# The gated product of the SwiGLU layers goes to an SBUF buffer instead of back to PSUM

## The chip, the cores and the metric

One core of one Trainium2 chip runs the whole program. The metric is the device time of one execution in microseconds (us). The engines are named as in the profile: PE is TensorE, DVE is VectorE, ACT is ScalarE, POOL is GpSimd, SP is SyncE (it only issues loads here).

## The reference, cut to what matters

Two request groups (1024 and 256 tokens, together 1280 rows of 1024 features) go through two layers. Each layer is a mixer (latent attention beside a spatial gating unit) and then a SwiGLU network with an inner width of 2816. Only the SwiGLU part is touched:

```python
D_FF = 2816
h = _rmsnorm(x, g_pre_ffn[l]) * (1 + sc2) + sh2
f = (jax.nn.silu(h @ w_gate[l]) * (h @ w_up[l])) @ w_down[l]
x = x + ga2 * _rmsnorm(f, g_post_ffn[l])
```

All of it is float32.

## The kernel before, in words

**Splitting.** A float32 matrix product is made of three matmuls on split operands: every operand is a high part (rounded to the type fp32r) and a low part (what the rounding left), and the products low x high, high x low and high x high are summed in PSUM (lines L595 to L597). So every operand needs two elementwise operations before TensorE can use it. For the weights GpSimd does this: each piece (128 partitions x 1024 values, 512 KB) is copied to `w_hi` (L580) and then `w_lo = raw - w_hi` (L582). For the activations ScalarE writes the high part and VectorE the low part.

**The SwiGLU loop.** The 1280 tokens are done in two halves of 640, for two layers, so there are four passes ("halves" below). A pass walks over 22 tiles of 128 inner features, `j` = 0 to 21. For each tile TensorE computes gate and up, each as two chunks `c` of 320 tokens, in four PSUM banks: gate in banks 0 and 1, up in banks 2 and 3 (24 matmuls for each chunk). Then, for each chunk:

1. ScalarE takes SiLU of the gate chunk into the SBUF tile `stage` (`silu_chunk`, L1271).
2. VectorE multiplies the up chunk in PSUM by `stage`, and writes the product back to the same PSUM bank (`gated_product`, L1667). Semaphore `s_a32`.
3. ScalarE copies the product from PSUM to the high part of a ring of four slots in `ht_hi` (`gated_chunk`, L1278). Semaphore `s_ah`.
4. VectorE computes the low part, PSUM minus high part, into `ht_lo` (`gated_low`, L1673). Semaphore `s_al`.

TensorE may write the up bank of the next tile once `s_al` says that step 4 of this tile's chunk is done.

**The down product.** Two tiles make a pair `m` = 0 to 10. TensorE's order is: gate and up of tile 2m, `down(m - 1)`, gate and up of tile 2m + 1, and at the end of the pass `down(10)`. A down product has ten parts (5 token tiles x 2 column halves of 512), six matmuls each, and they alternate between only two PSUM banks, 4 and 5. Part `n` waits until VectorE has added part `n - 2` to `tokm` (`add_down`, L1683, or L1686 for the first pair; semaphore `s_acc`). `down(m)` also waits by `s_al` for the low parts of its pair.

**VectorE's order** is that of its program: for each tile product, low part, product, low part (chunk 0, then chunk 1), and in each even tile with m > 0 the ten additions of the down product behind them. In the second half of a layer the normalization and residual work of finished tokens (L1321, L1378, L1380, L1401) stands between them for tiles 1 to 5, and in some tiles the split of the next rows (L1357, L1358).

**GpSimd's order** is that of the weight pieces: gate and up of tile `j`, then the down rows of tile `j`. Gate and up of tile `j + 2` may overwrite those of tile `j` once both up chunks of tile `j` are computed (`pool.wait_ge(s_u, 2 * (tile_no(l, 0, b) - 1))`), so GpSimd starts a new pair of pieces at the moment at which the up product of a tile ends. Between the two operations of one piece it waits on a semaphore of its own.

`o_low` is a small SBUF tile of the attention part (ScalarE writes it, VectorE reads it), in use before and after the SwiGLU loops only.

Of the kernel before, what the change touches and what calls it, by code (L numbers as in the profile page):

```python
# [18 lines left out]
F32 = mybir.dt.float32  # L19
F32R = mybir.dt.float32r  # L20
ALU = mybir.AluOpType
# [3 lines left out]
P = 128  # L25
# [8 lines left out]
def trunk_program(nc, a, y_prompt, y_sample):  # L34
# [41 lines left out]
    with ctx:  # L76
        ctx.enter_context(nc.allow_non_contiguous_dma(reason="columns of gains, modulation and spatial bias, one element per partition"))

        def sb(name, shape, dt=F32):
            return ctx.enter_context(nc.sbuf_tensor(name, shape, dt))  # L80
# [12 lines left out]
        x_old = sb("x_old", [P, 2, HB])  # L93
        stage = sb("stage", [P, D])
        tbank = sb("tbank", [P, 2, HB])
        o_low = sb("o_low", [P, 2, VD])
        sgu_row = sb("sgu_row", [P, DB])
        squares = sb("squares", [P, 2, HB], mybir.dt.bfloat16)
        v_smp = sb("v_smp", [P, TS, P], F32R)
# [2 lines left out]
        sin_t = sb("sin_t", [P, TP, HR])  # L102
        cols = sb("cols", [P, 78])
        stat = sb("stat", [P, 64])
        ps = ctx.enter_context(nc.psum_tensor("ps", [P, 8, HB], F32))
        psf = ps[:, :, :].rearrange("p b n -> p (b n)")

# [478 lines left out]
        def _(pe):  # L586
# [36 lines left out]
            for l in range(L):  # L623
# [210 lines left out]
                for half in range(2):  # L834
                    if half:
                        for gi in range(2):
                            for k in range(KT):
                                if k not in EARLY_K:
                                    transpose_ffn(("ffn", l, 1, gi, k))
                    else:  # L840

                        for t in (NT - 2, NT - 1):
                            for c in range(2):
                                after_reader(pe, ("outp", l, t, c))
                    pe.wait_ge(s_ht, ht_count("ffn", l, half))
                    tok0 = half * HTOK

                    def gate_up(j):
                        jj = tile_no(l, half, j)
                        for i, (name, done, read) in enumerate((("w_gate", s_g, s_sil), ("w_up", s_u, s_al))):  # L850
                            pe.wait_ge(s_w, last_piece[(l, name, half * FT + j)])
                            for c in range(2):
                                if jj:
                                    pe.wait_ge(read, 2 * (jj - 1) + c + 1)
                                for k in range(KT):
                                    rhs = [h[:, k, tok0 + c * 320:tok0 + (c + 1) * 320] for h in (ht_hi, ht_lo)]
                                    ins = product(ps[:, 2 * i + c, 0:320], [x[:, k, :] for x in w_gu(j, i)], rhs, k == 0, k == KT - 1)
                                ins.then_inc(done, 1)

                    def down(m):  # L860
                        mm = pair_no(l, half, m)
                        pe.wait_ge(s_al, 2 * tile_no(l, half, 2 * m + 2))
                        pe.wait_ge(s_w, last_piece[(l, "w_down", half * FT + 2 * m + 1)])
                        for n in range(DPP):
                            t, c = divmod(n, 2)
                            if mm * DPP + n >= 2:
                                pe.wait_ge(s_acc, mm * DPP + n - 1)
                            for i in range(2):
                                act = [x[:, t * P:(t + 1) * P] for x in act_ring(half, (2 * m + i) % 4)]
                                ins = product(ps[:, 4 + n % 2, :], act, [x[:, c * HB:(c + 1) * HB] for x in w_dn(half * FT + 2 * m + i)], i == 0, i == 1)  # L870
                            ins.then_inc(s_dn, 1)

                    for m in range(PAIRS):
                        gate_up(2 * m)
                        if m:
                            down(m - 1)
                        gate_up(2 * m + 1)
                        for key in ahead(l, half, 2 * m + 1):
                            transpose_ffn(key)
                    down(PAIRS - 1)  # L880
# [3 lines left out]
        def _(act):  # L884
# [108 lines left out]
            for l in range(L):  # L993
# [261 lines left out]
                for half in range(2):  # L1255
                    if half:
                        for gi in range(2):
                            for k in range(KT):
                                if k not in EARLY_K:
                                    modulated_row_bank(("ffn", l, 1, gi, k))  # L1260
                        if l + 1 < L:
                            act.wait_ge(s_ht, ht_count("ffn", l, 1))
                            load_cols(l + 1, 0)
                            load_gains(l + 1)

                    def silu_chunk(j, c):
                        n = 2 * tile_no(l, half, j) + c
                        act.wait_ge(s_g, n + 1)
                        if n >= 2:
                            act.wait_ge(s_a32, n - 1)  # L1270
                        act.activation(stage[:, c * 320:(c + 1) * 320], ps[:, c, 0:320], ACT.Silu).then_inc(s_sil, 1)  # L1271

                    def gated_chunk(j, c):
                        n = 2 * tile_no(l, half, j) + c
                        act.wait_ge(s_a32, n + 1)
                        if c == 0 and j % 2 == 0 and j >= 4:
                            act.wait_ge(s_dn, DPP * (pair_no(l, half, j // 2) - 1))
                        act.activation(act_ring(half, j % 4)[0][:, c * 320:(c + 1) * 320], ps[:, 2 + c, 0:320], ACT.Copy).then_inc(s_ah, 1)  # L1278

                    for j in range(FT):  # L1280
                        if half == 1 and j == 0:
                            load_gate(l, 1, 0)
                        store_waiting()
                        for c in range(2):
                            silu_chunk(j, c)
                        for c in range(2):
                            gated_chunk(j, c)
                        if half == 1 and j == 0:
                            load_after_gate(l, 1, 0)
                        if half == 1 and 1 <= j <= HT_:  # L1290
                            residual(l, 1, j - 1)
                        for key in ahead(l, half, j):
                            if key[0] == "mix" and key[3] == EARLY_K[0]:
                                act.wait_ge(s_colr, 2 * l + 3)
                            modulated_row_bank(key)
                    if half:
                        for t in range(HT_, NT if l == L - 1 else HT_):
                            act.wait_ge(s_acc, DPP * (pair_no(l, 1, PAIRS) - 1) + 2 * (t - HT_ + 1))
                            residual(l, 1, t)
                            store_waiting()  # L1300
                    act.wait_ge(s_acc, DPP * pair_no(l, half, PAIRS))
# [4 lines left out]
        def _(dve):  # L1306
# [98 lines left out]
            for l in range(L):  # L1405
# [247 lines left out]
                for half in range(2):  # L1653
# [8 lines left out]
                    def gated_product(j, c):  # L1662
                        n = 2 * tile_no(l, half, j) + c
                        dve.wait_ge(s_u, n + 1)
                        dve.wait_ge(s_sil, n + 1)
                        up = ps[:, 2 + c, 0:320]
                        dve.tensor_tensor(up, up, stage[:, c * 320:(c + 1) * 320], ALU.mult).then_inc(s_a32, 1)  # L1667

                    def gated_low(j, c):
                        n = 2 * tile_no(l, half, j) + c  # L1670
                        dve.wait_ge(s_ah, n + 1)
                        hi, lo = (x[:, c * 320:(c + 1) * 320] for x in act_ring(half, j % 4))
                        dve.tensor_tensor(lo, ps[:, 2 + c, 0:320], hi.bitcast(F32), ALU.subtract).then_inc(s_al, 1)  # L1673

                    def add_down(m):
                        for n in range(DPP):
# [13 lines left out]
                    for m in range(PAIRS):  # L1690
                        for j in (2 * m, 2 * m + 1):
                            norm_waiting()
                            for c in range(2):
                                gated_product(j, c)
                                gated_low(j, c)
                            if j % 2 == 0 and m:
                                add_down(m - 1)
                            if half == 1 and j == 0:
                                form_gate(l, 1, 0)
                            if half == 1 and 1 <= j <= HT_:  # L1700
                                residual(l, 1, j - 1)
                                if l < L - 1:
                                    waiting.append((l, 1, j - 1))
                            for key in ahead(l, half, j):
                                split_row_bank(key)
# [37 lines left out]
```

## Time and profile before

| | |
|---|---|
| median of 3 runs | 3700.81 us (3690.44 to 3701.65) |
| the profiled execution | 3690.44 us |
| span of its trace, first to last instruction | 3688.6 us |
| mean granted TensorE clock | 0.958 |
| PE busy | 3356.2 us (91%) |
| DVE busy | 1583.4 us (43%) |
| ACT busy | 1031.6 us (28%) |
| POOL busy | 1396.3 us (38%) |

How to read it: times are those of one execution, taken by the profiler. Busy time counts only instructions that work on data. A granted clock of 1.00 is TensorE at 2.4 GHz, 0.50 is 1.2 GHz. An engine that is not the bottleneck loses nothing by its idle time, so the shares alone don't say what bounds the kernel. In the timelines below "idle before <-releaser" tells how long the engine had stood idle before the instruction, and on which instruction's result it had waited.

### The profile page before, as it was taken

To read this page: it belongs to the slowest core of one execution; us is meant where nothing else is said; L and a number is where in the kernel's file an instruction comes from. 1 tells how busy PE (TensorE), PEld (TensorE's weight loads), DVE (VectorE), ACT (ScalarE), POOL (GpSimd) and SP (SyncE) were. 2 spreads that over 40 slices of the span, in tenths; PEclk is the share of its full clock that TensorE was granted. 3 is DMA by queue.
4 is the path that set the end of the run, shared out by engine and by line. 5 is a ranking of instruction groups with operands and counts; after the bars stand their busy time and mean duration, and the time that the engine had idled before them with its cause. 6 is when DMAs were issued, how large, how long until landed. Compare 5 with 4: busy or idle time off the path is not lost. (4 is left out here: it accounts for less than half of the span.)

```text
span 3688.6 us, 48829 instructions
## 1 busy us (share of the span) xinstructions
PE 3356.2 (91%) x19532; PEld 3022.7 (82%) x19532; DVE 1583.4 (43%) x2807; ACT 1031.6 (28%) x2298; POOL 1396.3 (38%) x804
## 2 busy tenths in 40 slices
PE   5997888888999999899988978887999999999996
PEld 2987777767899998889988767776789999899996
DVE  3115777764333333433333146887333333352223
ACT  2323455553200101210014234777330011121001
POOL 2210577830544454445540302000045444455441
PEclk7998999989999999999999988998999999999998
DMA  6205554432322223322223134111232222233221
GB/s 209 69 20 151 144 157 134 147 100 75 123 78 75 69 80 80 110 80 76 79 68 102 57 113 136 26 38 55 81 120 75 75 75 69 86 120 92 80 75 63
DMA packets 397728, 337.90 MB, mean 92 GB/s; under 512 B 107192, under 2 KB 325000, under 8 KB 397504
## 3 DMA queue, kind: packets, MB, share of 16 engines
q1 hardware_dynamic: 249808, 233.18, 20.7%
q10 hardware_dynamic: 147696, 101.61, 9.4%
q8 instruction: 156, 2.56, 0.3%
q14 instruction: 68, 0.56, 0.0%
HBM read 282.87 MB, written 51.87 MB: 91 GB/s over the span
## 5 line engine op out<-in xcount | busy, mean ns | idle before, releaser
L580 POOL TENSOR_SCALAR w_hi<-raw 128x1024 fp32r<-128x1024 f32 (+2 forms) x400 | 438.1, 1095 | 2183.9 <-PE ps L597 2051.7
L582 POOL TENSOR_TENSOR w_lo<-raw,w_hi 128x1024 fp32r<-128x1024 f32 (+2 forms) x400 | 965.9, 2415 | 33.3
L595 PE MATMUL ps<-ht_lo,w_hi 128*128 128x320 f32 x2816 | 874.1, 310 | 4.9 <-DVE ht_lo L1358 3.0
L596 PE MATMUL ps<-ht_hi,w_lo 128*128 128x320 f32 x2816 | 872.4, 310 | 0.0
L597 PE MATMUL ps<-ht_hi,w_hi 128*128 128x320 f32 x2816 | 872.3, 310 | 0.0
L595 PE MATMUL ps<-w_lo,ht_hi 128*128 128x512 f32 (+2 forms) x2040 | 785.6, 385 | 60.4 <-DVE ht_lo L1358 22.5
L596 PE MATMUL ps<-w_hi,ht_lo 128*128 128x512 f32 (+2 forms) x2040 | 778.5, 382 | 0.0
L597 PE MATMUL ps<-w_hi,ht_hi 128*128 128x512 f32 (+2 forms) x2040 | 777.1, 381 | 0.0
L595 PEld LDWEIGHTS ps<-ht_lo,w_hi 128*128 128x128 f32 x2816 | 530.7, 188 | 8.1 <-DVE ht_lo L1358 3.8
L596 PEld LDWEIGHTS ps<-ht_hi,w_lo 128*128 128x128 f32 x2816 | 530.8, 188 | 1.6
L597 PEld LDWEIGHTS ps<-ht_hi,w_hi 128*128 128x128 f32 x2816 | 530.6, 188 | 0.0
L595 PEld LDWEIGHTS ps<-w_lo,ht_hi 128*128 128x128 f32 x2040 | 393.1, 193 | 130.9 <-DVE ht_lo L1358 24.1
L597 PEld LDWEIGHTS ps<-w_hi,ht_hi 128*128 128x128 f32 x2040 | 392.5, 192 | 65.5
L596 PEld LDWEIGHTS ps<-w_hi,ht_lo 128*128 128x128 f32 x2040 | 393.2, 193 | 61.7
L1667 DVE TENSOR_TENSOR ps<-ps,stage 128x320 f32<-128x320 f32 x176 | 87.8, 499 | 823.1 <-PE ps L597 814.5
L1683 DVE TENSOR_TENSOR tokm<-ps,tokm 128x512 f32<-128x512 f32 x400 | 275.8, 690 | 246.8 <-PE ps L597 246.8
L1271 ACT ACTIVATE stage<-ps 128x320 f32<-128x320 f32 x176 | 75.6, 437 | 924.6 <-PE ps L597 915.9
L1278 ACT ACTIVATE ht_hi<-ps 128x320 fp32r<-128x320 f32 x176 | 77.0, 438 | 560.7 <-DVE ps L1667 560.7
L606 PE MATMUL ps<-ident,tokm 128*128 128x128 f32 x580 | 107.4, 322 | 102.0 <-ACT tbank L935 47.5
L1547 DVE TENSOR_TENSOR ht_lo<-ps,ht_hi 128x512 fp32r<-128x512 f32 (+1 forms) x288 | 177.9, 653 | 37.8 <-ACT ht_hi L1148 36.6
L1536 DVE TENSOR_REDUCE stat<-ps 128x1 f32<-128x1024 f32 (+1 forms) x160 | 169.0, 1056 | 49.4 <-PE ps L597 49.0
L606 PEld LDWEIGHTS ps<-ident,tokm 128*128 128x128 f32 x580 | 78.9, 162 | 127.5 <-ACT tbank L935 36.9
(127 smaller groups left out, 3690.4 us busy)
## 6 DMA issues: line engine op xcount, KB each, us to landing
raw<-in_w_gate_dram SPq DMA_DIRECT2D x88, 512.0 KB, 3.8
raw<-in_w_up_dram SPq DMA_DIRECT2D x88, 512.0 KB, 3.8
raw<-in_w_down_dram SPq DMA_DIRECT2D x88, 512.0 KB, 3.5
raw<-in_w_mod_dram SPq DMA_DIRECT2D x80, 512.0 KB, 4.1
x_rows<-tokm ACTq DMA_DIRECT2D x30, 512.0 KB, 5.0
x_old<-x_rows ACTq DMA_DIRECT2D x30, 512.0 KB, 4.3
kv_rows<-stage ACTq DMA_DIRECT2D x20, 512.0 KB, 3.3
tokm<-kv_rows ACTq DMA_DIRECT2D x30, 320.0 KB, 4.2
```

What stands on the lines that cost most here:

```text
L580: pool.tensor_scalar(hi, r, 1.0, 0.0, ALU.mult, ALU.add).then_inc(s_whi, 1)
L582: pool.tensor_tensor(lo, r, hi.bitcast(F32), ALU.subtract).then_inc(s_w, 1)
L595: pe.matmul(out, lhs[0], rhs[1], start=first, stop=False)
L596: pe.matmul(out, lhs[1], rhs[0], start=False, stop=False)
L597: return pe.matmul(out, lhs[0], rhs[0], start=False, stop=last)
L606: ins = pe.transpose(ps[:, b, i * P:(i + 1) * P], src, ident[:, :])
L1271: act.activation(stage[:, c * 320:(c + 1) * 320], ps[:, c, 0:320], ACT.Silu).then_inc(s_sil, 1)
L1278: act.activation(act_ring(half, j % 4)[0][:, c * 320:(c + 1) * 320], ps[:, 2 + c, 0:320], ACT.Copy).then_inc(s_ah, 1)
L1536: link(dve.tensor_reduce(c, psf[:, (u % 2) * 1024:(u % 2) * 1024 + w], AX.X, ALU.max))
L1547: dve.tensor_tensor(lo, ps[:, 4 + c, 0:w * P].rearrange("p (k q) -> p k q", q=P), hi.bitcast(F32), ALU.subtract).then_inc(s_ptl, 1)
L1667: dve.tensor_tensor(up, up, stage[:, c * 320:(c + 1) * 320], ALU.mult).then_inc(s_a32, 1)
L1683: dve.tensor_tensor(f, ps[:, 4 + n % 2, :], f, ALU.add).then_inc(s_acc, 1)
```

## The change

The product of step 2 goes to a new SBUF tile `gated32` (two chunks of 320 values), and steps 3 and 4 read it from there. TensorE's up chunk now waits for step 2 of the previous tile (`s_a32`) instead of step 4 (`s_al`). VectorE does both products of a tile first and then both low parts. The product of a chunk waits for the low part of the same chunk of the previous tile. `o_low` becomes a view into `gated32`.

```diff
-        o_low = sb("o_low", [P, 2, VD])
+        gated32 = sb("gated32", [P, 2, 320])
...
+        o_low = gated32[:, :, 0:VD]
...
                     def gate_up(j):
                         jj = tile_no(l, half, j)
-                        for i, (name, done, read) in enumerate((("w_gate", s_g, s_sil), ("w_up", s_u, s_al))):
+                        for i, (name, done, read) in enumerate((("w_gate", s_g, s_sil), ("w_up", s_u, s_a32))):
...
-                        act.activation(act_ring(half, j % 4)[0][:, c * 320:(c + 1) * 320], ps[:, 2 + c, 0:320], ACT.Copy).then_inc(s_ah, 1)
+                        act.activation(act_ring(half, j % 4)[0][:, c * 320:(c + 1) * 320], gated32[:, c, :], ACT.Copy).then_inc(s_ah, 1)
...
                         dve.wait_ge(s_sil, n + 1)
-                        up = ps[:, 2 + c, 0:320]
-                        dve.tensor_tensor(up, up, stage[:, c * 320:(c + 1) * 320], ALU.mult).then_inc(s_a32, 1)
+                        if n >= 2:
+                            dve.wait_ge(s_al, n - 1)
+                        dve.tensor_tensor(gated32[:, c, :], ps[:, 2 + c, 0:320], stage[:, c * 320:(c + 1) * 320], ALU.mult).then_inc(s_a32, 1)
...
-                        dve.tensor_tensor(lo, ps[:, 2 + c, 0:320], hi.bitcast(F32), ALU.subtract).then_inc(s_al, 1)
+                        dve.tensor_tensor(lo, gated32[:, c, :], hi.bitcast(F32), ALU.subtract).then_inc(s_al, 1)
...
                             for c in range(2):
                                 gated_product(j, c)
+                            for c in range(2):
                                 gated_low(j, c)
                             if j % 2 == 0 and m:
                                 add_down(m - 1)
```

## Rows read from the trace of the kernel before

**Rows 1.** Costliest groups: count | busy us, mean ns | idle before, releaser.
```profile
L595 PE MATMUL ps<-ht_lo,w_hi 128*128 128x320 f32 x2816 | 874.1, 310 | 4.9 <-DVE ht_lo L1358 3.0
L1667 DVE TENSOR_TENSOR ps<-ps,stage 128x320 f32<-128x320 f32 x176 | 87.8, 499 | 823.1 <-PE ps L597 814.5
```

**Rows 2.** TensorE's waits: us in total, times, longest us.
```profile
PE ps L595 <- DVE tokm L1683: 14.0, 4, 5.2
...
PE ps L595 <- DVE ht_lo L1673: 6.3, 4, 1.6
```

**Rows 3.** Timeline of VectorE, tile 18 of the first pass: start, duration (us).
```profile
1344.77 0.50 DVE L1667 TENSOR_TENSOR ps<-ps,stage 128x320 f32<-128x320 f32 x1 [2.03 <-PE ps L597]
1345.77 0.49 DVE L1673 TENSOR_TENSOR ht_lo<-ps,ht_hi 128x320 fp32r<-128x320 f32 x1 [0.51 <-ACT ht_hi L1278]
1346.18 0.68 DVE L1683 TENSOR_TENSOR tokm<-ps,tokm 128x512 f32<-128x512 f32 x1
```

**Rows 4.** Timeline of GpSimd in the same stretch.
```profile
1344.89 1.05 POOL L580 TENSOR_SCALAR w_hi<-raw 128x1024 fp32r<-128x1024 f32 x1 [3.51 <-PE ps L597]
1346.03 2.40 POOL L582 TENSOR_TENSOR w_lo<-raw,w_hi 128x1024 fp32r<-128x1024 f32 x1
```

**Rows 5.** Timeline of TensorE, same stretch: first matmuls of down parts 0 and 2.
```profile
1344.57 0.39 PE L595 MATMUL ps<-w_lo,ht_hi 128*128 128x512 f32 x1
...
1347.31 0.39 PE L595 MATMUL ps<-w_lo,ht_hi 128*128 128x512 f32 x1
```

**Rows 6.** Three lines of VectorE: ns min/median/max, first and last start.
```profile
L1380 DVE TENSOR_TENSOR tokm<-tokm,x_old x40: 1224/1226/3326, 836.0 to 3683.8; 128x1024 f32<-128x1024 f32 x40
...
L1439 DVE TENSOR_TENSOR ht_lo<-tokm,ht_hi x20: 674/679/2834, 284.1 to 2163.1; 128x512 fp32r<-128x512 f32 x20
...
L1547 DVE TENSOR_TENSOR ht_lo<-ps,ht_hi x288: 401/681/693, 402.3 to 2560.0; 128x512 fp32r<-128x512 f32 x128, 128x256 fp32r<-128x256 f32 x16
```

**Rows 7.** Timeline of VectorE, a residual in the second pass.
```profile
1553.34 1.45 DVE L1378 SCALAR_TENSOR_TENSOR tokm<-tokm,stat,gate_row 128x1024 f32<-128x1024 f32 x1
1554.82 3.32 DVE L1380 TENSOR_TENSOR tokm<-tokm,x_old 128x1024 f32<-128x1024 f32 x1
```

**Rows 8.** Timeline of GpSimd in that stretch.
```profile
1552.67 1.05 POOL L580 TENSOR_SCALAR w_hi<-raw 128x1024 fp32r<-128x1024 f32 x1 [12.79 <-PE ps L597]
1553.80 3.26 POOL L582 TENSOR_TENSOR w_lo<-raw,w_hi 128x1024 fp32r<-128x1024 f32 x1
```

**Rows 9.** Timeline of VectorE, eight like subtractions in a row (merged).
```profile
2150.05 8.98 DVE L1439 TENSOR_TENSOR ht_lo<-tokm,ht_hi 128x512 fp32r<-128x512 f32 x8
```

**Rows 10.** Timeline of GpSimd in that stretch.
```profile
2151.23 1.49 POOL L580 TENSOR_SCALAR w_hi<-raw 128x1024 fp32r<-128x1024 f32 x1
2152.81 2.66 POOL L582 TENSOR_TENSOR w_lo<-raw,w_hi 128x1024 fp32r<-128x1024 f32 x1
```

**Rows 11.** Timeline of TensorE: three matmuls that follow an idle time.
```profile
1415.80 0.51 PE L595 MATMUL ps<-w_lo,ht_hi 128*128 128x512 f32 x1 [1.59 <-DVE ht_lo L1673]
...
145.05 0.44 PE L595 MATMUL ps<-w_lo,ht_hi 128*128 128x384 f32 x1 [2.66 <-DVE ht_lo L1358]
...
122.09 0.44 PE L595 MATMUL ps<-w_lo,ht_hi 128*128 128x384 f32 x1 [3.12 <-DVE ht_lo L1358]
```

**Rows 12.** Windows behind the last two: stretch, length, busy (count) by engine, clock, DMA, GB/s.
```profile
124.00:126.00 2.00, 2.00 (x8) 2.00 (x7) 0.00 (x0) 0.00 (x0) 0.00 (x0) 0.50 0.04 8
...
147.00:149.00 2.00, 2.00 (x14) 2.00 (x13) 0.00 (x0) 0.00 (x0) 0.00 (x0) 1.00 0.04 8
```

**Rows 13.** Timeline of GpSimd: a narrower piece, tile 20 of the second pass.
```profile
1882.95 0.83 POOL L580 TENSOR_SCALAR w_hi<-raw 128x768 fp32r<-128x768 f32 x1 [3.51 <-PE ps L597]
1883.87 1.85 POOL L582 TENSOR_TENSOR w_lo<-raw,w_hi 128x768 fp32r<-128x768 f32 x1
```

**Rows 14.** Timelines of VectorE and GpSimd, tile 2 of the second pass.
```profile
1488.50 0.49 DVE L1667 TENSOR_TENSOR ps<-ps,stage 128x320 f32<-128x320 f32 x1
...
1488.17 2.35 POOL L582 TENSOR_TENSOR w_lo<-raw,w_hi 128x1024 fp32r<-128x1024 f32 x1
```

## The prediction

> **What bounds the kernel now.** I read the page first, then TensorE's waits, then the timelines of single tiles. In the SwiGLU loop TensorE is the bound. All 2816 first matmuls of gate and up parts together had 4.9 us of idle time before them, and the low part L1673 is not among what released them [rows 1]. It made TensorE wait only four times, 6.3 us in all, up to 1.6 us each [rows 2]: once at the end of each pass, where `down(10)` needs the last tile. Four more waits, 14.0 us with a longest of 5.2, are on an addition L1683 [rows 2]; two long ones of these, and one on L1686 like them, stand in tiles 2, 4 and 6 of the second pass.
>
> So the wait that the change relaxes (up bank free at `s_a32`, not `s_al`) holds nothing up. What matters is how late VectorE may be. In tile 18 of the first pass the second product starts at 1344.77, the second low part ends at 1346.26 and the first addition at 1346.86 [rows 3]. Down part 0 starts at 1344.57 and part 2, which needs that addition, at 1347.31 [rows 5]. The reader is to see a slack of 1347.31 - 1346.86 = 0.45 us. Whatever delays VectorE in an even tile by more than 0.45 us stops TensorE, and TensorE can't win it back.
>
> GpSimd starts `w_hi` at 1344.89, 0.12 us after the second product, and `w_lo` at 1346.03 [rows 4], because the same event releases both: the end of the up product. This is so in 36 of the 40 even tiles that have additions. The exceptions are tiles 2, 4 and 6 of the second pass (late, below) and tile 20 of the last pass, where no weights are left to split.
>
> **The change, part by part.**
>
> *Product to SBUF.* One SBUF input and one PSUM input as before, 499 ns [rows 1]; the writing side changes. L1673 (PSUM and SBUF in, SBUF out) is the same kind of operation, 0.49 us [rows 3], so nothing.
>
> *ScalarE reads SBUF.* The 0.51 us between product and low part is its copy [rows 3]. It is covered: in the new order the first low part comes 0.5 us after the second product began, when the first copy is long done, and the second copy runs beside the first low part. Bounds 0 and 0.1 us in each last tile; I take 0.
>
> *The new wait of the product on the low part of the previous tile.* VectorE runs in order, so it is fulfilled when reached. Behind it stand only VectorE's own instructions. Cost 0.
>
> *Order: both products, then both low parts.* Before, the first low part was done while TensorE computed the second up chunk. Now it stands behind the second product. If nothing interfered VectorE would still end at about the same time: product 0.50, low 0.49, low 0.49 = 1.48 us, against 0.50 + 0.51 + 0.49 = 1.50. But it moves to the moment at which GpSimd begins.
>
> *The low part reads two SBUF tiles.* This is what costs. In the length of an undisturbed instruction it changes nothing: 679 ns with both inputs in SBUF against 681 with one in PSUM, for 512 values [rows 6]. The Trainium skill ("VectorE: DVE Perf Modes", on the TRN2 errata) gives VectorE a fixed cost of 58 cycles from SBUF against 120 from PSUM. By it two low parts would be some 0.13 us shorter (estimate from that page), and 35 stalls 4.5 us less; the medians just named don't show it, so I leave it out.
>
> Under a running GpSimd instruction it is different. Maxima of 3326 against a median of 1226, and 2834 against 679, are found for the two-SBUF-input lines, while L1547 with one input in PSUM never passes 693 [rows 6]; L1673 is of that second kind today. A residual shows the order of events. `w_hi` runs until 1553.72 [rows 8]; L1378, issued at 1553.34, ends at 1554.79 [rows 7], 1.07 us after it. `w_lo`, issued at 1553.80, takes 3.26 instead of 2.40 [rows 4, 8] and ends at 1557.06, 2.27 after L1378 [rows 8]. L1380, issued at 1554.82, ends at 1558.14, 1.08 after `w_lo`; alone it takes 1.23 [rows 6, 7]. So each waits for the other's whole instruction, and one that waited ends its own length less 0.15 us after its release. By the rule alone, without the 0.15 us of overlap, three handovers would be 0.45 us later, and the sum below some 16 us more.
>
> Can VectorE do both low parts in one turn? Eight subtractions in a row with two SBUF inputs took 8.98 us, until 2159.03 [rows 9]. `w_lo` ended at 2155.47 after 2.66, `w_hi` before it took 1.49 [rows 10]: they were held up by 0.44 and 0.26 us, one subtraction each at most. The 3.56 us left after 2155.47 hold the other six. So the turns alternate, one instruction each.
>
> *Put into tile 18:* product ends at 1345.27. Low 0 waits for `w_hi` (to 1345.94) and ends 0.34 later, 1346.28. `w_lo` then runs 2.27, to 1348.55. Low 1 ends 0.34 later, 1348.89, against 1346.26: 2.63 late. The first addition, which began 0.08 before the low part's end [rows 3], runs 1348.81 to 1349.49. Part 2 starts then instead of at 1347.31: a stall of 2.2 us. The first matmul after a stall takes 0.51 instead of 0.39 [rows 5, 11], so 2.3 us. The additions behind it read one SBUF tile and PSUM, and keep up. Bounds: 0 (low 1 slips in ahead of `w_lo`) and 2.8 (low 0 loses its turn as well, 0.5 more). I take 2.3, as rows 7 to 10 are the same operations on the same engines.
>
> Sum:
> - 35 even tiles with full pieces: 35 x 2.3 = 80.5.
> - Tile 20 of the second pass, whose pieces are 0.83 and 1.85 us [rows 13]: `w_hi` ends 0.96 after the product's start, low 0 at 1.30, `w_lo` at 3.01, low 1 at 3.35, addition at 3.95, and part 2 was due at 2.54: 1.4 + 0.1 = 1.5.
> - Tiles 2, 4, 6 of the second pass: the second product starts at 1488.50 and its low part ended 1.49 later, at 1489.99; `w_lo` runs from 1488.17 [rows 14]. One low part must wait for it, so the last ends at 1491.2 or 1491.3. TensorE stands already: 3 x 1.4 = 4.2, with 0.1 for the residual chain ahead of it.
> - Last tiles of three passes (`down(10)` waits for the low parts; the fourth has no GpSimd work): 1.6 us now, later by 2.63, 2.63 and 1.86: 7.1.
> - Clock after these three, now stalls of 3.5 to 4.2 us. After an idle time of 3.12 us the granted clock was 0.50 and 8 matmuls ran in 2 us, after 2.66 us it stayed at 1.00 with 14 [rows 11, 12]. That loses 0.86 us in 2 us; some 3 us of it (estimate) are 1.3 each, 3 x 1.3 = 3.9.
> - Odd tiles: the low parts end 2.6 us late too, but the next product comes 72 matmuls later (two gate chunks and one up chunk), and `down` reads them after a whole further tile: 0. If that cover were gone, 2.2 us each.
> - Removed wait of TensorE: at most the 4.9 us of rows 1, none of it on L1673: 0.
>
> 80.5 + 1.5 + 4.2 + 7.1 + 3.9 = 97.2 us.
>
> **The rivals.**
>
> *A. The clock falls too.* A stall of 2.3 us lies below the 2.66 us at which the clock held, but near it, and one more half-clock stretch in each of 36 tiles adds up to 36 x 1.3 = 47 us: 3690.4 + 97 + 47 = 3835. For it: the small distance. Against it: TensorE is busy without a break for two tiles' 192 matmuls and eight down parts between two such stalls.
>
> *B. The low parts slip through (not slower).* If low 1 goes ahead of `w_lo`, it ends at about 1346.75, the addition at 1347.35, and part 2 starts at its time: 0.1 us x 36, and 0.5 in each of three last tiles, +5 us: 3695 to 3706. The point from which it decides is the slack of 0.45 us. Against it stand rows 9 and 10.
>
> *C. The relaxed wait brings something.* TensorE's 4.9 us of idle time before gate and up [rows 1], at most 0.1%, if VectorE is not held up at all: 3686 to 3696.
>
> **How the numbers follow.** The sum was made against the profiled execution: 3690.4 + 97.2 = 3788. Its time is the lowest of three, 10 us under the median of 3700.81, on which the same sum gives 3798. I take 3795, as two of the three lie up there. Chances: main forecast 0.72, A 0.14, B 0.08, C 0.02, something else that is slower 0.04. About 0.3% (11 us) is what a measurement of this kernel can tell from no change. Slower: 0.90. Same: 0.08. Faster: 0.02. The main forecast with stalls of 2.0 to 2.7 us spans 3778 to 3812. The range goes down to 3768 for stalls of 1.8 us and up to 3848, for A on the median; B and C stay outside.
>
> **What would show it.** Right: L1673's new line with durations between 0.5 and 2.9 us instead of a flat 0.49, the two of a tile at about 1.0 and 2.6; `w_lo` at up to 2.7; TensorE's waits on the addition L1683 at some 40 times and 85 us; DVE busy time up by some 84 tiles x 2.7 = 227 us; gate and up matmuls unchanged at 310 ns. Wrong: low parts flat at 0.49 (no shared resource for this shape), or `w_lo` starting after both low parts (B), or granted clock under 1.00 in the middle of the first pass (A). It would also be wrong if GpSimd's later turns delayed weights so that TensorE waited on L582, which it does not now in the loop.

## The result, and the profile of the kernel after

The change made the kernel slower: 3807.35 us (median of 4 runs, 3804.15 to 3820.03) against 3698.57 us for the kernel before (3690.44 to 3701.65). The ratio is 1.0295, with an interval from 1.0271 to 1.0320. Predicted were 3795 us and a range from 3768 to 3848. The span of the profiled execution rose from 3688.6 to 3804.7 us, by 116.1 us; DVE's busy time rose from 1583.4 to 1797.6 us.

The first view is the page's list of the costliest groups, kernel after (count | busy us, mean ns | idle before, releaser):

```profile
L596 PE MATMUL ps<-ht_lo,w_hi 128*128 128x320 f32 x2816 | 873.3, 310 | 4.9 <-DVE ht_lo L1359 3.0
...
L1669 DVE TENSOR_TENSOR gated<-ps,stage 128x320 f32<-128x320 f32 x176 | 86.0, 491 | 806.1 <-PE ps L598 797.1
...
L1675 DVE TENSOR_TENSOR ht_lo<-gated,ht_hi 128x320 fp32r<-128x320 f32 x176 | 316.2, 1834 | 1.0
L1279 ACT ACTIVATE ht_hi<-gated 128x320 fp32r<-128x320 f32 x176 | 82.8, 472 | 549.3 <-DVE gated L1669 549.3
```

The gate and up matmuls are as before, 310 ns, and the same 4.9 us of idle time stand ahead of them [rows 1]. The product takes 491 ns against 499 [rows 1]. The line that changed is the low part L1675: a mean of 1834 ns, where it took 0.49 us before [rows 3]. TensorE's waits (us in total, times, longest us) show where that arrives:

```profile
PE ps L596 <- DVE tokm L1685: 83.3, 37, 6.4
...
PE ps L596 <- DVE ht_lo L1675: 13.3, 4, 4.1
PE ps L596 <- DVE tokm L1688: 12.3, 4, 6.1
```

L1685 and L1688 are the additions of the down product, L1683 and L1686 of before. They had four waits with 14.0 us [rows 2] and the one of 4.93 us on L1686; now they have 41, 95.6 us in total. The wait on the low parts at the ends of the passes doubled, from 6.3 us [rows 2] to 13.3.

One even tile (tile 20 of the first pass) shows the mechanism. VectorE's timeline:

```profile
1412.70 0.49 DVE L1669 TENSOR_TENSOR gated<-ps,stage 128x320 f32<-128x320 f32 x1 [3.03 <-PE ps L598]
1413.11 1.11 DVE L1675 TENSOR_TENSOR ht_lo<-gated,ht_hi 128x320 fp32r<-128x320 f32 x1
1414.15 2.66 DVE L1675 TENSOR_TENSOR ht_lo<-gated,ht_hi 128x320 fp32r<-128x320 f32 x1
1416.73 1.27 DVE L1685 TENSOR_TENSOR tokm<-ps,tokm 128x512 f32<-128x512 f32 x2
```

GpSimd's in the same stretch:

```profile
1412.83 1.06 POOL L581 TENSOR_SCALAR w_hi<-raw 128x1024 fp32r<-128x1024 f32 x1 [3.13 <-PE ps L598]
1413.97 2.49 POOL L583 TENSOR_TENSOR w_lo<-raw,w_hi 128x1024 fp32r<-128x1024 f32 x1
```

And TensorE's, the first matmul of down part 2:

```profile
1417.46 0.50 PE L596 MATMUL ps<-w_lo,ht_hi 128*128 128x512 f32 x1 [2.05 <-DVE tokm L1685]
```

`w_hi` runs until 1413.89, and the first low part ends at 1414.22. `w_lo` runs until 1416.46, and the second low part ends at 1416.81. The addition follows, and TensorE begins part 2 at 1417.46, 4.76 us after the second product's start. Before it was 2.54 us (1347.31 - 1344.77 [rows 3, 5]), so part 2 starts 2.22 us late. The idle time of 2.05 us that the profile gives is 0.17 shorter: it counts from the end of the matmul ahead, and in this trace a matmul that doesn't wait starts 0.23 us after the one ahead, which takes 0.39. Each low part ends 0.33 or 0.35 us after the GpSimd instruction ahead of it: the two engines take turns, one whole instruction each. Before, `w_lo` overlapped the low part and the first addition [rows 3, 4], and neither was late. The Trainium skill ("SBUF — State Buffer", "Who interferes with whom") states this sharing for VectorE operations with two SBUF inputs, and this trace agrees: 1834 ns with two SBUF inputs, 0.49 us with one.

The stall stands in all 35 even tiles that the prediction counts, with 2.04 or 2.05 us of idle time each.

### The profile page after: what moved, and what is told of

Read it like the earlier page. It is cut to its first block and busy times, and to the rows that moved or that the text cites. A ratio compares the mean times of both kernels' runs of the same rounds, so it can differ in the third digit from the quotient of the medians.

```text
span 3804.7 us, 48831 instructions
## 1 busy us (share of the span) xinstructions
PE 3386.0 (89%) x19532; PEld 3033.0 (80%) x19532; DVE 1797.6 (47%) x2807; ACT 1038.8 (27%) x2298; POOL 1426.3 (37%) x804
## 5 line engine op out<-in xcount | busy, mean ns | idle before, releaser
L581 POOL TENSOR_SCALAR w_hi<-raw 128x1024 fp32r<-128x1024 f32 (+2 forms) x400 | 458.7, 1147 | 2270.2 <-PE ps L598 2135.0
L596 PE MATMUL ps<-w_lo,ht_hi 128*128 128x512 f32 (+2 forms) x2040 | 798.5, 391 | 145.8 <-DVE tokm L1685 83.3
L597 PE MATMUL ps<-w_hi,ht_lo 128*128 128x512 f32 (+2 forms) x2040 | 787.1, 386 | 0.0
L1669 DVE TENSOR_TENSOR gated<-ps,stage 128x320 f32<-128x320 f32 x176 | 86.0, 491 | 806.1 <-PE ps L598 797.1
L1685 DVE TENSOR_TENSOR tokm<-ps,tokm 128x512 f32<-128x512 f32 x400 | 272.6, 689 | 253.9 <-PE ps L598 253.9
L1675 DVE TENSOR_TENSOR ht_lo<-gated,ht_hi 128x320 fp32r<-128x320 f32 x176 | 316.2, 1834 | 1.0
L1279 ACT ACTIVATE ht_hi<-gated 128x320 fp32r<-128x320 f32 x176 | 82.8, 472 | 549.3 <-DVE gated L1669 549.3
```

What stands on the lines that cost most here:

```text
L581: pool.tensor_scalar(hi, r, 1.0, 0.0, ALU.mult, ALU.add).then_inc(s_whi, 1)
L596: pe.matmul(out, lhs[0], rhs[1], start=first, stop=False)
L597: pe.matmul(out, lhs[1], rhs[0], start=False, stop=False)
L1669: dve.tensor_tensor(gated32[:, c, :], ps[:, 2 + c, 0:320], stage[:, c * 320:(c + 1) * 320], ALU.mult).then_inc(s_a32, 1)
L1675: dve.tensor_tensor(lo, gated32[:, c, :], hi.bitcast(F32), ALU.subtract).then_inc(s_al, 1)
L1685: dve.tensor_tensor(f, ps[:, 4 + n % 2, :], f, ALU.add).then_inc(s_acc, 1)
```

## The experiments

Ratios are to the kernel before, timed on the same chip in the same job, with 95% intervals. The kernel each edit starts from is named.

### 1. Only the order of VectorE's operations

From the kernel before, with the product still going back to PSUM:

```diff
                             for c in range(2):
                                 gated_product(j, c)
+                            for c in range(2):
                                 gated_low(j, c)
```

> The kernel before with one part of the change: both products of a tile first, then both low parts, all still in PSUM. Theory (turns on the SBUF port shared with GpSimd, which only a low part with two SBUF inputs needs): every low part keeps 0.49 us, the second ends 1.5 us after the second product's start as before, no stall at down part 2, ratio 1.000 within 0.3%. Rival (the order itself costs, because the first low part now stands in front of the additions): the second low part ends 0.5 us later or more, part 2 stalls, up to 36 x 0.1 to 2.3 us, 3704 to 3790 us.

Measured: 3694.95 us against 3699.14, ratio 0.9991 [0.9980, 1.0003]. TensorE's wait on the addition:

```profile
PE ps L595 <- DVE tokm L1683: 12.3, 4, 4.2
```

Four waits, as before the change [rows 2]. The low parts (ns, min/median/max):

```profile
L1673 DVE TENSOR_TENSOR ht_lo<-ps,ht_hi x176: 478/486/494, 987.4 to 3649.2; 128x320 fp32r<-128x320 f32 x176
```

In the new order, but with one input in PSUM, none of the 176 is held up. In tiles 2, 4 and 6 of the second pass, where VectorE is late already, the order even helps: the stalls there are 3.94, 4.22 and 3.93 us, against 4.93, 5.21 and 4.93 before, because VectorE no longer waits 0.50 us for ScalarE's copy after each product.

### 2. Only the buffer

From the kernel after, with the old order:

```diff
                             for c in range(2):
                                 gated_product(j, c)
-                            for c in range(2):
                                 gated_low(j, c)
```

> The changed kernel with VectorE's old order (product, low part, product, low part); the low parts still read two SBUF tiles. Theory of turns: low part 0 runs before GpSimd starts and takes 0.49 us; low part 1 is issued 1.03 us after the second product's start, waits only for the end of w_hi (1.17) and ends at 1.51, ahead of w_lo (due at 1.26, pushed to 1.5). So no stall at part 2 in 36 tiles; in tiles 2, 4, 6 of the second pass 1.2 us each, about +4 us: 3700 to 3708, ratio 1.000 to 1.003. Rival (an SBUF source under a busy GpSimd is slow as such, whatever the order): most of the +109 us stays, above 3780 us.

Measured: 3705.06 us, ratio 1.0013 [1.0002, 1.0025]. VectorE's timeline at a second product:

```profile
1337.61 0.49 DVE L1669 TENSOR_TENSOR gated<-ps,stage 128x320 f32<-128x320 f32 x1 [2.00 <-PE ps L598]
1338.64 0.49 DVE L1675 TENSOR_TENSOR ht_lo<-gated,ht_hi 128x320 fp32r<-128x320 f32 x1 [0.54 <-ACT ht_hi L1279]
```

GpSimd's there:

```profile
1337.73 1.05 POOL L581 TENSOR_SCALAR w_hi<-raw 128x1024 fp32r<-128x1024 f32 x1 [10.52 <-PE ps L598]
1338.87 2.53 POOL L583 TENSOR_TENSOR w_lo<-raw,w_hi 128x1024 fp32r<-128x1024 f32 x1
```

The low part reads two SBUF tiles here too and takes 0.49 us. Before its second low part VectorE waits 0.54 us for ScalarE's copy. When it then starts at 1338.64, `w_hi` is nearly done (1338.78) and `w_lo` begins only at 1338.87: the low part falls around the gap and goes ahead of `w_lo`. So neither half of the change costs anything to speak of in the ordinary tiles. It takes both: the buffer makes the two engines share something, and the order puts two low parts behind each other at the moment at which GpSimd starts.

Tiles 2, 4 and 6 of the second pass are different. There a `w_lo` is already running when the second low part comes [rows 14], and the buffer alone makes the stalls as long as in the kernel after: 6.11, 6.39 and 6.11 us, against 6.11, 6.41 and 6.10 there and 4.93, 5.21 and 4.93 before.

### 3. GpSimd starts behind the low parts

From the kernel after. GpSimd's wait for the up product gets a second one behind it (and likewise for the next layer's first block):

```diff
                         pool.wait_ge(s_u, 2 * (tile_no(l, 0, b) - 1))
+                        pool.wait_ge(s_al, 2 * (tile_no(l, 0, b) - 1))
```

> The changed kernel, but GpSimd starts the next gate and up pieces only when both low parts are done (one more wait). Theory of turns: both low parts take 0.49 us again, w_hi begins 1.4 us later, which its idle time of 3.5 us and more covers: no stalls at part 2, 3690 to 3706 us, ratio within 0.3% of before. Rival (GpSimd's delay reaches TensorE): waits of TensorE on w_lo L582 or its like appear, 1 us x 88 tiles, about 3790 us.

Measured: 3675.58 us, ratio 0.9948 [0.9929, 0.9968]. TensorE's waits on the addition:

```profile
PE ps L598 <- DVE tokm L1687: 4.9, 4, 2.6
```

All 35 stalls are gone, with order and buffer as in the kernel after, so the collision with GpSimd is their whole cause. The expectation was "no change" against before, and it missed: the kernel is 0.5% faster. The gain lies in tiles 2, 4 and 6 of the second pass. Before, the normalization ahead of the products ran beside GpSimd (timeline of VectorE, kernel before):

```profile
1484.65 2.54 DVE L1401 TENSOR_SCALAR tokm<-tokm,stat 128x1024 f32<-128x1024 f32 x1 [3.97 <-DMA x_rows<-tokm]
1487.10 0.49 DVE L1667 TENSOR_TENSOR ps<-ps,stage 128x320 f32<-128x320 f32 x1
```

and in this experiment:

```profile
1490.82 0.85 DVE L1404 TENSOR_SCALAR tokm<-tokm,stat 128x1024 f32<-128x1024 f32 x1 [2.83 <-DMA x_rows<-tokm]
1491.59 0.88 DVE L1671 TENSOR_TENSOR gated<-ps,stage 128x320 f32<-128x320 f32 x2
```

GpSimd waits for low parts that stand behind the normalization on VectorE. So only the last 0.3 us of an earlier piece run beside it, and it takes 0.85 us instead of 2.54. The stalls of these tiles went from about 5 us to 0.4. This operation reads one SBUF tile beside its scalars, not two, and was held up all the same. In the kernel before, its durations (ns, min/median/max) were:

```profile
L1401 DVE TENSOR_SCALAR tokm<-tokm,stat x30: 753/754/2848, 842.8 to 2735.5; 128x1024 f32<-128x1024 f32 x30
```

So it isn't only lines with two SBUF inputs that GpSimd can hold up, as the prediction's comparison of three lines suggests [rows 6].

### 4. The same wait in the kernel before

```diff
                         pool.wait_ge(s_u, 2 * (tile_no(l, 0, b) - 1))
+                        pool.wait_ge(s_al, 2 * (tile_no(l, 0, b) - 1))
```

> The kernel before (products and low parts in PSUM, old order) with GpSimd's wait for the low parts alone. It asks whether the SBUF buffer has any part in the gain of the kernel that had both (ratio 0.9948). Theory (the gain comes from GpSimd being idle when L1401 of tiles 2, 4, 6 runs; the buffer gives nothing): the three stalls shrink from 5 us to under 1 us here too, 3676 to 3686 us, ratio 0.993 to 0.997. Rival (freeing the up bank early gives the gain): ratio 0.998 to 1.002.

Measured: 3683.01 us, ratio 0.9948 [0.9931, 0.9964]. That is the gain of experiment 3 without the buffer, so the buffer itself gives nothing that the medians show. The stalls of tiles 2, 4 and 6 are 1.32, 1.92 and 1.50 us, not under 1 as expected, and 1.0 to 1.5 us longer than in experiment 3. About 1 us of this is what the order alone takes from each of them in experiment 1. The first one:

```profile
1491.82 0.50 PE L597 MATMUL ps<-w_lo,ht_hi 128*128 128x512 f32 x1 [1.32 <-DVE tokm L1688]
```

### 5. The relaxed wait taken back

From the kernel after:

```diff
-                        for i, (name, done, read) in enumerate((("w_gate", s_g, s_sil), ("w_up", s_u, s_a32))):
+                        for i, (name, done, read) in enumerate((("w_gate", s_g, s_sil), ("w_up", s_u, s_al))):
```

> The changed kernel with TensorE's up chunks waiting for the low part of the previous tile again. Theory (the relaxed wait holds nothing up and gives nothing, since low part 1 ends at latest 4.1 us after the second product's start and the next tile's up chunk comes 48 gate matmuls, 7 us, after it at the earliest): same as the changed kernel, 3804 to 3820 us, ratio to before 1.027 to 1.032, 36 stalls of 2.05 us. Rival (the relaxed wait pays part of the cost back): above 3825 us, with waits of the 320-column matmuls on the low part.

Measured: 3809.37 us, ratio 1.0296 [1.0282, 1.0311], as the kernel after.

```profile
PE ps L596 <- DVE tokm L1685: 83.2, 37, 6.4
```

The earlier release of the up bank, the point at which TensorE could have gained, is worth nothing here.

### 6. GpSimd's low part in two halves

From the kernel after:

```diff
-                pool.tensor_tensor(lo, r, hi.bitcast(F32), ALU.subtract).then_inc(s_w, 1)
+                w2 = m * n // 2
+                pool.tensor_tensor(lo[:, 0:w2], r[:, 0:w2], hi.bitcast(F32)[:, 0:w2], ALU.subtract)
+                pool.tensor_tensor(lo[:, w2:m * n], r[:, w2:m * n], hi.bitcast(F32)[:, w2:m * n], ALU.subtract).then_inc(s_w, 1)
```

> The changed kernel with each w_lo split into two instructions of half the width (some 1.25 us each instead of 2.40). Theory of turns: low part 1 waits for the first half only, ends 2.96 us after the second product's start instead of 4.1, stall at part 2 of 1.0 instead of 2.1 us: 36 x 1.15 + some 7 = +48 us, 3740 to 3755 us. Rival (what counts is that GpSimd is busy, not the length of its single instruction): the stalls stay at 2.05 us and the time at 3805 or above.

Measured: 3717.31 us, ratio 1.0057 [1.0042, 1.0072]. VectorE:

```profile
1388.16 0.49 DVE L1671 TENSOR_TENSOR gated<-ps,stage 128x320 f32<-128x320 f32 x1 [3.03 <-PE ps L600]
1388.57 2.62 DVE L1677 TENSOR_TENSOR ht_lo<-gated,ht_hi 128x320 fp32r<-128x320 f32 x2
```

GpSimd:

```profile
1388.29 1.05 POOL L581 TENSOR_SCALAR w_hi<-raw 128x1024 fp32r<-128x1024 f32 x1 [2.69 <-PE ps L600]
1389.43 1.41 POOL L584 TENSOR_TENSOR w_lo<-raw,w_hi 128x512 fp32r<-128x512 f32 x1
1390.80 1.52 POOL L585 TENSOR_TENSOR w_lo<-raw,w_hi 128x512 fp32r<-128x512 f32 x1
```

TensorE:

```profile
PE ps L598 <- DVE tokm L1687: 35.0, 34, 2.6
```

The second low part now ends 3.03 us after the product's start (1391.19), 0.35 after the first half (1390.84), instead of 4.11; the halves and it alternate. The ordinary stall is 0.97 us instead of 2.05. If the low parts waited for GpSimd's work as a whole, halving its instructions would have moved nothing. The mechanism came out as expected; the time, expected at 3740 to 3755, did not. The estimate had counted only the ordinary stalls and left out what shorter turns give elsewhere, which experiment 7 then tests and locates.

### 7. The halves in the kernel before

```diff
-                pool.tensor_tensor(lo, r, hi.bitcast(F32), ALU.subtract).then_inc(s_w, 1)
+                w2 = m * n // 2
+                pool.tensor_tensor(lo[:, 0:w2], ...)
+                pool.tensor_tensor(lo[:, w2:m * n], ...).then_inc(s_w, 1)
```

> The kernel before with each w_lo in two instructions of half the width. It asks why the changed kernel with half pieces cost only 18 us where 48 were expected. Theory (the half pieces cost 1.26 us in each even tile there, but they also end the 5 us stalls of tiles 2, 4, 6 of the second pass, where VectorE waits for GpSimd's turns): in the kernel before only the second effect is left, the three stalls go below 1.5 us with their half clock, -12 to -19 us: 3680 to 3688, ratio 0.995 to 0.997. Rival (the 48 us were mis-sized in the ordinary tiles only): the three stalls stay near 5 us, ratio 0.999 to 1.002.

Measured: 3664.17 us against 3701.12, ratio 0.9899 [0.9882, 0.9915]: 37 us faster, where 12 to 19 were expected. In tiles 2, 4 and 6 of the second pass the stalls are 2.47, 1.28 and 1.24 us instead of 4.93, 5.21 and 4.93, 10 us less. A second part lies outside the SwiGLU loops. One VectorE line of the first layer's attention adds two SBUF tiles; its durations (ns, min/median/max) in the kernel before:

```profile
L1576 DVE TENSOR_TENSOR stage<-stage x40: 411/854/2502, 419.0 to 753.5; 2x256 f32<-2x256 f32 x40
...
  PE ps L744: 32.3, 27
  PE ps L774: 11.9, 6
```

and with the halves, where it is L1578:

```profile
L1578 DVE TENSOR_TENSOR stage<-stage x40: 411/868/1528, 420.3 to 742.3; 2x256 f32<-2x256 f32 x40
...
  PE ps L746: 23.6, 28
  PE ps L776: 9.9, 8
```

The longest one is 1.0 us shorter, a little under half a `w_lo`. The indented lines are TensorE's waits on it (us in total, times). They fell from 44.2 us to 33.5, and the whole stretch from 420.5 us (384.7 to 805.2) to 409.6 (383.6 to 793.2).

Compared place by place, the trace with halves is 12.2 us ahead at the first pass, and another 14.6 in the second pass from tile 0 to tile 8 (161.0 us from second product to second product, 175.6 before), where the half-clock stretches behind the stalls shrink too. It loses 6.5 us again elsewhere, most of it between the two layers, which gives the difference of the spans (3688.6 and 3668.4 us). Why it loses there is open. The rest of the 37 us of the medians is not located either: the profiled execution of before is the fastest of its runs, that with the halves the slowest of its four.

This also answers experiment 6. There the same stretch of the second pass took 157.4 us, 18.2 less than in the kernel before, and the first pass came 8.9 us earlier. Together these are some 27 of the 30 us by which that kernel was faster than expected.

### 8. Quarters, and three combinations

In the kernel before, `w_lo` in four instructions:

```diff
-                pool.tensor_tensor(lo, r, hi.bitcast(F32), ALU.subtract).then_inc(s_w, 1)
+                w4 = m * n // 4
+                for q in range(4):
+                    ins = pool.tensor_tensor(lo[:, q * w4:(q + 1) * w4], ...)
+                ins.then_inc(s_w, 1)
```

> The kernel before with each w_lo in four instructions of a quarter of the width. With halves the gain was 37 us: some 11 in the attention of layer 0, where GpSimd is busy 72% of the time, the rest mostly in tiles 2, 4, 6 of the second pass. Theory (VectorE waits for one whole GpSimd instruction at each turn): turns of 0.7 us instead of 1.3 give some more in the attention, 0 to 8 us: 3656 to 3668, ratio 0.988 to 0.991. Rival (the fixed cost of each GpSimd instruction and the more frequent turns make GpSimd late): above 3672, with waits of TensorE on w_lo.

Measured: 3662.56 us, 0.9905 [0.9889, 0.9922]; no further gain over halves. The three stalls shrink to 0.34 us, and the waits on the attention's line from 33.5 to 23.7 us, but TensorE now waits on the weights in the attention:

```profile
PE ps L777 <- POOL w_lo L584: 19.4, 9, 3.5
```

That wait was 2.4 us in the kernel before and 6.3 with halves. It is the sign that the expectation had named for its rival, beside a time that is the theory's.

In the kernel before, the normalization moved behind the products and additions of its tile:

```diff
-                            norm_waiting()
                             for c in range(2):
                                 gated_product(j, c)
                                 gated_low(j, c)
                             if j % 2 == 0 and m:
                                 add_down(m - 1)
+                            norm_waiting()
```

> The kernel before with one reordering: VectorE normalizes the finished rows (L1401 and its waits) after the products, low parts and additions of a tile instead of before them. Theory (in tiles 2, 4, 6 of the second pass VectorE comes late because L1401 waits for the row store and then for GpSimd's turn): the three stalls of 4.9 to 5.2 us go, with 1.3 us of half clock behind each, about -19 us: 3675 to 3685, ratio 0.995. Rival (the rows are then late elsewhere, or the stalls only shrink): ratio within 0.998 to 1.002.

Measured: 3678.11 us, 0.9944 [0.9929, 0.9959].

```profile
PE ps L595 <- DVE tokm L1683: 5.3, 4, 2.5
```

The three long stalls are gone; this is the same time that experiments 3 and 4 take away in another place. It does not add up with them. Experiment 4's wait and this move together:

```diff
+                        pool.wait_ge(s_al, 2 * (tile_no(l, 0, b) - 1))
...
-                            norm_waiting()
...
                                 add_down(m - 1)
+                            norm_waiting()
```

> The kernel before with GpSimd's wait and the late normalization together. Both act on the same three stalls, so the sum is not more than one of them: the remaining 0.4 us stalls go, 3674 to 3686 us, ratio 0.993 to 0.997. Rival (they add up): below 3668 us, ratio under 0.991.

Measured: 3682.51 us, 0.9946 [0.9933, 0.9959]. The halves and this move together:

```diff
+                pool.tensor_tensor(lo[:, 0:w2], ...)
+                pool.tensor_tensor(lo[:, w2:m * n], ...).then_inc(s_w, 1)
...
-                            norm_waiting()
...
                                 add_down(m - 1)
+                            norm_waiting()
```

> Half pieces and the late normalization together, in the kernel before. Both act on tiles 2, 4, 6 of the second pass, of whose stalls the half pieces leave little: same as half pieces alone within 0.2%, 3660 to 3668 us, ratio 0.988 to 0.991. Rival (they add up): below 3652 us, ratio under 0.987.

Measured: 3666.21 us, 0.9913 [0.9898, 0.9928]. Halves or quarters alone in the kernel before are the fastest version found, 1% under the kernel before and 3.8% under the kernel after.

## Why the prediction came out, step by step

To measure each stall I compared the distance between the second products of successive even tiles. After:

```profile
1368.54 0.49 DVE L1669 TENSOR_TENSOR gated<-ps,stage 128x320 f32<-128x320 f32 x1 [3.03 <-PE ps L598]
```

The next one is the 1412.70 shown above: 44.16 us. Before, the one at 1344.77 [rows 3] is followed by

```profile
1386.55 0.50 DVE L1667 TENSOR_TENSOR ps<-ps,stage 128x320 f32<-128x320 f32 x1 [2.03 <-PE ps L597]
```

which is 41.78 us. So a pair costs 2.38 us more here, and 2.32 to 2.39 in 30 of the 35. Of the 2.38 us, 2.22 are the late start of part 2; the rest is the slower matmuls behind it (the first takes 0.50 us instead of 0.39).

| step | predicted, us | measured, us |
|---|---|---|
| 35 ordinary even tiles | 80.5 (2.3 each) | 90.5: 30 at 2.32 to 2.39, 5 at 3.91 to 3.98 |
| tile 20, second pass | 1.5 | 1.6 |
| tiles 2, 4, 6, second pass | 4.2 | 5.5 |
| last tiles of three passes, and the clock after them | 7.1 + 3.9 | 8.4: 3.2, 3.4, and for the third the stall alone, 3.40 - 1.59 = 1.8 |
| sum | 97.2 | 106.0 |

The remaining 10 of the 116 us stand in no term: 3.4 ahead of the first pass, 6.5 between the end of the first layer's last pass and tile 2 of the next one, where the mixer stands (the half-clock stretch behind the third last tile is in it), and 0.1 at the end. The medians differ by 108.8 us only, so part of this is the spread of single executions; I did not locate it.

So the sum was short by 12 us against the medians and by 19 against the profiled executions. The time fell into the range, and near the 3795 us, also because the sum was put on a baseline near the median, and because the range reached up to 3848 for rival A.

*Size and place of the stall: right.* Part 2 was predicted to start 2.2 us late, and started 2.22 late. The second low part was predicted to end 4.12 us after the second product's start, and ended 4.11 after it; the low parts took 1.11 and 2.66 us against "about 1.0 and 2.6". The turns of one instruction each, read from eight subtractions in a row, carried over to two. Main reason: the same kinds of operation on the same two engines stood in the trace, in another stage. Experiments 1, 2, 3 and 6 each remove a different part of the chain and the stall goes, or shrinks to the predicted length.

*Product to SBUF, ScalarE from SBUF, the new wait: right at nothing.* ScalarE's copy takes 472 ns from SBUF. From PSUM, before, it took 438, 0.03 us less:

```profile
L1278 ACT ACTIVATE ht_hi<-ps 128x320 fp32r<-128x320 f32 x176 | 77.0, 438 | 560.7 <-DVE ps L1667 560.7
```

Experiment 2 holds all three and costs 0.13% (4.8 us), of which 3.5 stand in tiles 2, 4 and 6 of the second pass.

*Removed wait: right.* Experiment 5.

*VectorE's busy time:* predicted +227 us, measured +214. The low parts alone account for +230 (316.2 us, against 176 x 0.49 = 86); all other operations together were some 15 us less busy.

*The clock in ordinary tiles: the step that missed.* The prediction let the granted clock fall behind the last tiles alone, and set rival A, in which it falls at every stall, beside that. What came lies between. 30 of 35 stalls of 2.05 us left it at 1.00, and five did not, one of them in the first pass:

```profile
1016.47 0.50 PE L596 MATMUL ps<-w_lo,ht_hi 128*128 128x512 f32 x1 [2.05 <-DVE tokm L1688]
```

The stretches of 2 us behind it and behind the stall at 1417.46 (length, busy and count by engine, clock, DMA share, GB/s):

```profile
1018.00:1020.00 2.00, 2.00 (x7) 1.51 (x6) 0.69 (x1) 0.00 (x0) 1.17 (x1) 0.50 0.28 84
1419.00:1421.00 2.00, 2.00 (x10) 1.66 (x9) 1.13 (x2) 0.00 (x0) 1.20 (x1) 1.00 0.32 95
```

Granted clock 0.50 (1.2 GHz) with 7 matmuls, against 1.00 (2.4 GHz) with 10. The five cost 1.6 us each more than the others, 8 us that stand in no term of the sum. Read with rows 11, where an idle time of 2.66 us left the clock up, this says that the length of the one stall doesn't settle it. What does is open: the five stand at 1016, 1672, 1763, 2836 and 3471 us, with nothing before them that I could tell from the others. It doesn't look like chance: in experiment 5 (idle times of 2.04 or 2.05 us) the same five tiles and no others are followed by 0.50. The stretch behind the one that begins part 2 at 1766.11 there:

```profile
1768.00:1770.00 2.00, 2.00 (x6) 1.61 (x5) 0.50 (x1) 0.00 (x0) 0.82 (x1) 0.50 0.20 56
```

In experiment 6, where the idle times are 0.96 or 0.97 us, none is.

*Tiles 2, 4, 6: the term was too small.* Their stalls grew by 1.18, 1.20 and 1.17 us, near the forecast 1.4 each. But from the start of each stall to that of the next (for the third, to the second product of tile 8) the distances grew by 1.7, 2.5 and 1.3: the half-clock stretch behind the first two got longer as well. The second shows it most. Before, the 4 us behind the stall at 1539.99 and the next 4:

```profile
1540.00:1544.00 4.00, 4.00 (x12) 3.20 (x13) 1.23 (x2) 1.45 (x2) 0.00 (x0) 0.64 0.47 135
...
1544.00:1548.00 4.00, 4.00 (x19) 3.33 (x18) 2.08 (x3) 0.00 (x0) 0.00 (x0) 1.00 0.00 0
```

After, those behind the stall at 1574.64:

```profile
1574.60:1578.60 4.00, 3.96 (x9) 3.14 (x10) 1.28 (x2) 0.00 (x0) 0.00 (x0) 0.50 0.47 135
...
1578.60:1582.60 4.00, 4.00 (x15) 3.18 (x14) 1.39 (x2) 0.00 (x0) 0.00 (x0) 0.79 0.00 0
```

*The rivals.* B (the low parts slip through) did not happen with the new order, and does happen in experiment 2, where the low part meets the gap between `w_hi` and `w_lo`. C fell with experiment 5. A held in five tiles of 35.

## What to carry to other kernels

Before an input of a VectorE operation is moved from PSUM to SBUF, look at what GpSimd starts at that moment: the operation's length alone (0.49 us either way) says nothing, the length of GpSimd's instruction beside it (2.4 us) does. Two such operations in a row cost two turns, one in a gap costs none. Where VectorE's delay reaches TensorE, cutting GpSimd's instruction in two shortens each turn and pays even where no one had planned for the collision (1% here; four pieces brought no more than two).

## What the runs showed of the hardware

- VectorE and GpSimd alternate instruction by instruction when VectorE has two SBUF inputs; the blocked low part ended 0.33 to 0.35 us after its release, and takes 0.49 alone. The scaling L1401, with one SBUF tile and scalars, was held up too: 2.54 us in the kernel before, 0.75 alone.
- Idle times of TensorE of the same 2.05 us left the granted clock at 1.00 in 30 cases and were followed by 0.50 in 5, in the same 5 tiles in experiment 5.
- Cut in two, GpSimd's `w_lo` took 1.41 and 1.52 us in experiment 6, against 2.49 as a whole in the kernel after, each with its time held up, and in experiment 7 the longest run of the VectorE line in the attention fell by 1.0 us.
